# A hybrid decoder block on eight cores: one load of x, the table behind unit 1, map 0 inside the last group's columns

## What was changed

x is loaded by one DMA and not by two halves; the small load that touched unit 0 on ScalarE's queue and its wait are gone, and g1 is first on that queue. The rest of the table is issued behind unit 1 and not ahead of it; ScalarE waits for it after its first sigmoid, and VectorE makes its reciprocals of the counts after the first u. The waking matmuls go from 9, 6, 4 to 12, 4, 4. On TensorE the map of group 0 stands ahead of the last of the eight k tiles of group 3's columns, and ScalarE scales map 0 ahead of the copy of group 3, and map 3 ahead of loading the silu table. The low part of the last down unit's second half is made in two tiles with a semaphore for the first, and the last pass is split in the same way.

```diff
--- before.py
+++ after.py
@@ -89,7 +89,7 @@
 TAP_PAIRS = (TAPS + 1) // 2
 ACT_PART, PART = 6, 12
 POOL_TAPS = ((ACT_TAPS, ACT_TAPS + PART - ACT_PART, 2), (ACT_TAPS + PART - ACT_PART, TAPS - 1, 2), (TAPS - 1, TAPS, 1))
-WARM_UP = (9, 6, 4)
+WARM_UP = (12, 4, 4)
 
 
 def hybrid_block(nc, x_t, table, pool_w, final_g, units, out):
@@ -167,7 +167,6 @@
         fin_rstd = sb("fin_rstd", [P, 1])
         y = sb("y", [P, D])
         fin_g = sb("fin_g", [P, D])
-        touched = sb("touched", [P, KT])
 
         bank = [ctx.enter_context(nc.psum_tensor(f"bank{n}", [P, BANK], F32)) for n in range(8)]
 
@@ -184,9 +183,8 @@
         WARM_BANK, MS_BANK, LN_MEAN_BANK, LN_VAR_BANK, MS2_BANK = 6, 7, 6, 7, 5
         DOWN_BANK, FVALUE_BANK, TURNED_BANK, FGATE_BANK = (0, 1), (2, 3), (4, 5), (6, 7)
 
-        x_loaded = [sem(f"x_loaded{h}") for h in range(2)]
+        x_loaded = sem("x_loaded")
         g1_loaded = sem("g1_loaded")
-        units_touched = sem("units_touched")
         table_loaded = sem("table_loaded")
         pool_w_loaded = sem("pool_w_loaded")
         final_g_loaded = sem("final_g_loaded")
@@ -248,6 +246,7 @@
         first_half_lo = sem("first_half_lo")
         down_lo = sem("down_lo")
         bank0_lo = sem("bank0_lo")
+        last_tile_lo = sem("last_tile_lo")
         fgate_done = sem("fgate_done")
         fvalue_done = sem("fvalue_done")
         value_copied = sem("value_copied")
@@ -320,11 +319,11 @@
         @block.sync
         def _(sp):
 
-            for h in range(2):
-                sp.dma_start(x[:, halves(h), :], x_t[:, halves(h), :]).then_inc(x_loaded[h], 16)
+            sp.dma_start(x[:, :, :], x_t).then_inc(x_loaded, 16)
             sp.dma_start(ring[:, 0, :], units[0]).then_inc(unit_loaded[0], 16)
-            sp.dma_start(par[:, KT:TABLE], table[:, KT:TABLE]).then_inc(table_loaded, 16)
             for n in LOAD_ORDER:
+                if n == 2:
+                    sp.dma_start(par[:, KT:TABLE], table[:, KT:TABLE]).then_inc(table_loaded, 16)
                 if n == U_OUT_B:
                     sp.dma_start(pw[:, :, :], pool_w).then_inc(pool_w_loaded, 16)
                 if n >= RING:
@@ -337,7 +336,6 @@
                 first = BANK + h * HALF_BANK
                 sp.wait_ge(y1_ready, h + 1)
                 sp.dma_start(out[:, first:first + HALF_BANK], y[:, first:first + HALF_BANK]).then_inc(stored, 16)
-            sp.wait_ge(units_touched, 16)
             sp.wait_ge(stored, 3 * 16)
 
         @block.gpsimd
@@ -413,12 +411,11 @@
                 nc.scalar.activation(w_hi[:, s % SPLIT, :], ring[:, n % RING, :], ACT.Copy).then_inc(unit_hi, 1)
 
 
-            act.dma_start(touched[:, :], units[0, :, 0:KT]).then_inc(units_touched, 16)
             act.dma_start(par[:, 0:KT], table[:, 0:KT]).then_inc(g1_loaded, 16)
             act.wait_ge(made, 1)
             load_functions(ACT.Sqrt)
             for h in range(2):
-                act.wait_ge(x_loaded[h], 16)
+                act.wait_ge(x_loaded, 16)
                 nc.scalar.activation(sq[:, halves(h), :], x[:, halves(h), :], ACT.Square).then_inc(x_squared, 1)
             act.wait_ge(ms_done, 1)
             nc.scalar.activation(std1[:, :], bank[MS_BANK][:, 0:NX], ACT.Sqrt,
@@ -432,9 +429,9 @@
                                      ACT.Copy).then_inc(b_copied, 1)
 
 
-            act.wait_ge(table_loaded, 16)
             act.wait_ge(gate0_scaled, 1)
             nc.scalar.activation(sig[:, 0, :], gate0[:, :], ACT.Sigmoid).then_inc(sig_done, 1)
+            act.wait_ge(table_loaded, 16)
             for j in range(CT):
                 act.wait_ge(u_done, j + 1)
                 if j >= 2:
@@ -464,8 +461,8 @@
                                      scale=col("pool_scale", g)).then_inc(yb_ready, 1)
 
 
+            map_scale(0)
             b_copy(3)
-            map_scale(0)
             load_functions(ACT.Sqrt)
             map_scale(1)
             for h in range(2):
@@ -476,8 +473,8 @@
             act.wait_ge(ln_var_done, 1)
             nc.scalar.activation(ln_std[:, :], bank[LN_VAR_BANK][:, 0:N1], ACT.Sqrt,
                                  bias=eps[:, 0:1]).then_inc(ln_std_done, 1)
+            map_scale(3)
             load_functions(ACT.Silu)
-            map_scale(3)
             for j in range(CT):
                 act.wait_ge(z_done, j // 2 + 1)
                 nc.scalar.activation(mixed[:, j, :], z[:, j, :], ACT.Silu, scale=col("ln_g", j),
@@ -561,7 +558,7 @@
                 nc.vector.tensor_tensor(sq_sum[:, 2 * h:2 * h + 2, :], sq[:, 4 * h:4 * h + 2, :],
                                         sq[:, 4 * h + 2:4 * h + 4, :], ALU.add).then_inc(sq_added, 1)
                 dve.wait_ge(g1_loaded, 16)
-                dve.wait_ge(x_loaded[h], 16)
+                dve.wait_ge(x_loaded, 16)
                 nc.vector.tensor_tensor(xg[:, halves(h), :], x[:, halves(h), :],
                                         col("g1", h * half, half).unsqueeze(2).broadcast_to([P, half, NX]),
                                         ALU.mult).then_inc(x_scaled, 1)
@@ -573,10 +570,6 @@
                 nc.vector.tensor_tensor(xn[:, halves(h), :], xg[:, halves(h), :],
                                         rstd1[:, :].unsqueeze(1).broadcast_to([P, half, NX]),
                                         ALU.mult).then_inc(xn_ready, 1)
-            dve.wait_ge(table_loaded, 16)
-            dve.wait_ge(made, MADE)
-            nc.vector.reciprocal(inv_count[:, :, 0:EDGE], col("counts", 0, CT * EDGE).rearrange(
-                "p (g e) -> p g e", g=CT)).then_inc(count_made, 1)
 
 
             dve.wait_ge(gate_proj, 1)
@@ -587,6 +580,10 @@
             dve.wait_ge(u0_done, 1)
             dve.wait_ge(value_proj, 1)
             nc.vector.tensor_tensor(u[:, 0, :], bank[VALUE_BANK[0]][:, 0:NX], u0[:, :], ALU.mult).then_inc(u_done, 1)
+            dve.wait_ge(table_loaded, 16)
+            dve.wait_ge(made, MADE)
+            nc.vector.reciprocal(inv_count[:, :, 0:EDGE], col("counts", 0, CT * EDGE).rearrange(
+                "p (g e) -> p g e", g=CT)).then_inc(count_made, 1)
 
             def gated(j):
 
@@ -701,6 +698,17 @@
                                     ALU.mult).then_inc(rstd2_ready, 1)
             dve.wait_ge(rstd2_ready, 1)
 
+            def last_lo_tile(a):
+
+                i, part = PAIRS - 1, slice(a * D + BANK, (a + 1) * D)
+                n, s = UNIT_OF["down", i], SPLIT_OF["down", i]
+                dve.wait_ge(*loaded(n))
+                dve.wait_ge(unit_hi, s + 1)
+                dve.wait_ge(*split_read(s - SPLIT))
+                nc.vector.tensor_tensor(w_lo[:, s % SPLIT, part], ring[:, n % RING, part],
+                                        w_hi[:, s % SPLIT, part].bitcast(F32),
+                                        ALU.subtract).then_inc(down_lo if a else last_tile_lo, 1)
+
             def lo_half(i, h):
 
                 n, s = UNIT_OF["down", i], SPLIT_OF["down", i]
@@ -758,9 +766,13 @@
                                         ALU.subtract).then_inc(gv_ready, 1)
                 if i not in HALVED:
                     lo_part("down", i)
-                elif i != PAIRS - 2:
+                elif i == 0:
                     lo_half(i, 0)
                     lo_half(i, 1)
+                elif i == PAIRS - 1:
+                    lo_half(i, 0)
+                    last_lo_tile(0)
+                    last_lo_tile(1)
 
             dve.wait_ge(fsq_done, 1)
             nc.vector.tensor_scalar(fin_bias[:, :], half_ms[:, 0:1], EPS, None, ALU.add).then_inc(fin_bias_made, 1)
@@ -800,10 +812,10 @@
 
             warm_up(WARM_UP[2])
 
-            def columns(w, tile, into, tokens, ready, src):
+            def columns(w, tile, into, tokens, ready, src, some=range(KT)):
 
                 cols = w.rearrange("p (a k n) -> p a k n", a=2, k=KT)[:, tile, :, :]
-                for k in range(KT):
+                for k in some:
                     pe.wait_ge(ready, k // half + 1)
                     mm = nc.tensor.matmul(into, cols[:, k, :], src[:, k, NX - tokens:NX], start=k == 0,
                                           stop=k == KT - 1)
@@ -819,10 +831,12 @@
                 columns(w, 0, bank[GATE_BANK[j % 2]][:, 0:NX], NX, ready, src).then_inc(gate_proj, 1)
                 columns(w, 1, bank[VALUE_BANK[j % 2]][:, 0:NX], NX, ready, src).then_inc(value_proj, 1)
 
-            def group_columns(n):
+            def group_columns(n, some=range(KT)):
                 g = GROUP_ORDER[n]
-                columns(unit(U_B + n // 2), n % 2, bank[B_BANK[g]][:, NB_FIRST[g]:NB], NB - NB_FIRST[g], xn_ready,
-                        xn).then_inc(b_proj, 1)
+                mm = columns(unit(U_B + n // 2), n % 2, bank[B_BANK[g]][:, NB_FIRST[g]:NB], NB - NB_FIRST[g],
+                             xn_ready, xn, some)
+                if some[-1] == KT - 1:
+                    mm.then_inc(b_proj, 1)
 
             def group_map(n):
 
@@ -861,9 +875,11 @@
 
 
 
-            for n in range(CT):
```

(11 more changed lines are left out.)

## The computation

```python
def reference(x, norm_mix_g, w_in, conv_a_w, conv_a_b, ln_a_g, ln_a_b, pool_w,
              pool_scale, w_out, norm_ffn_g, w_up, conv_f_w, conv_f_b, w_down, norm_final_g):
    for l in range(DEPTH):                        # DEPTH 1, D_MODEL 1024, D_CONV 512, D_FF 2816
        h = _rmsnorm(x, norm_mix_g[l])
        proj = h @ w_in[l]
        a_val, a_gate, b_in = jnp.split(proj, [D_CONV, 2 * D_CONV], axis=-1)
        ya = _conformer_conv_mixer(a_val, a_gate, conv_a_w[l], conv_a_b[l], ln_a_g[l], ln_a_b[l])
        yb = _multiscale_pool_mixer(b_in, pool_w[l], pool_scale[l])
        x = x + jnp.concatenate([ya, yb], axis=-1) @ w_out[l]
        h = _rmsnorm(x, norm_ffn_g[l])
        gate, val = jnp.split(h @ w_up[l], 2, axis=-1)
        gate = _causal_dwconv(gate, conv_f_w[l], conv_f_b[l])
        x = x + (jax.nn.silu(gate) * val) @ w_down[l]
    return _rmsnorm(x, norm_final_g)
```

## Baseline

| | before |
|---|---|
| median of 3 runs | 167.19 us (166.56 to 167.44) |
| profiled execution | 166.52 us, span of its slowest core 164.7 us |
| TensorE matmul busy | 155.8 us (95%) |
| VectorE busy | 122.2 us (74%) |
| ScalarE busy | 99.6 us (61%) |
| GpSimd busy | 25.1 us (15%) |
| DMA, SyncE's queue | 46.95 MB, 86.0% of the 16 engines' span |
| spans of the cores | 163.1 to 164.7 us |
| granted TensorE clock, mean of a core | 0.989 to 0.998 |

### Its profile

How to read it: one execution, slowest core, us unless ns; L and a number is a source line. 1 busy time by engine, 2 the same in 40 slices (tenths; PEclk the granted TensorE clock), 3 DMA queues, 4 the chain that set the end, 5 groups by cost and what they waited for, 6 DMA issues and landing times.

```text
span 164.7 us, 3023 instructions; the slowest of 8 cores (163.1 to 164.7 us)
## 1 busy us (share of the span) xinstructions
PE 155.8 (95%) x1158; PEld 147.5 (90%) x1158; DVE 122.2 (74%) x175; ACT 99.6 (61%) x177; POOL 25.1 (15%) x38
## 2 busy tenths in 40 slices
PE   7988999998999999999999999999999999999970
PEld 7878999998899999989898999999898999989740
DVE  0384499998526797979798888978788887938972
ACT  3342999957776877547292927466382737567541
POOL 3001888899200000000000000000000000000000
PEclk9999999999999999999999999999999999999999
DMA  5899999999999999999999999999999999820003
GB/s 129 205 291 310 340 352 303 342 340 324 340 332 326 334 342 324 348 346 300 370 324 316 344 344 346 322 338 358 320 336 354 326 338 316 289 107 2 0 0 127
DMA packets 7645, 47.41 MB, mean 288 GB/s; under 512 B 1104, under 2 KB 1488, under 8 KB 2128
## 3 DMA queue, kind: packets, MB, share of 16 engines
q1 hardware_dynamic: 7200, 46.95, 86.0%
q10 hardware_dynamic: 432, 0.27, 0.6%
HBM read 46.70 MB, written 0.52 MB: 287 GB/s over the span
## 4 chain that ended last, share of the span: by engine, by line
PE 61%; DMA 26%; DVE 5%; issue 3%; ACT 2%; SPq 1%; DVEq 0%; ACTq 0%
DMA ring<-units 26%; PE bank L907 22%; PE bank L901 13%; PE bank L808 13%; PE bank L848 9%; PE bank L964 2%; DVE w_lo L661 1%; ACT w_hi L413 1%; DVE taps L735 1%; DVE w_lo L714 1%; PE bank L933 1%; PE bank L838 1%; PE bank L986 1%; SPq L324 0%; ACT xn L543 0%
## 5 line engine op out<-in xcount | busy, mean ns | idle before, releaser
L413 ACT ACTIVATE w_hi<-ring 128x2048 fp32r<-128x2048 f32 x22 | 41.8, 1901 | 3.0 <-DMA ring<-units 3.0
L661 DVE TENSOR_TENSOR w_lo<-ring,w_hi 128x2048 fp32r<-128x2048 f32 x18 | 41.0, 2290 | 3.0 <-ACT w_hi L413 2.8
L901 PE MATMUL bank<-xg,ring 128*128 128x130 f32 x352 | 41.1, 275 | 0.0
L901 PEld LDWEIGHTS bank<-xg,ring 128*128 128x128 f32 x352 | 40.3, 191 | 0.1
L907 PE MATMUL bank<-w_hi,x_hi 128*128 128x256 f32 x88 | 24.9, 283 | 0.0
L907 PE MATMUL bank<-w_hi,x_lo 128*128 128x256 f32 x88 | 24.6, 280 | 0.0
L907 PE MATMUL bank<-w_lo,x_hi 128*128 128x256 f32 x88 | 24.6, 279 | 0.0
L524 ACT ACTIVATE taps<-gate,par 128x128 f32<-128x128 f32 x22 | 9.7, 487 | 23.1 <-DVE gate L725 23.1
L808 PE MATMUL bank<-xn,ring 128*128 128x160 f32 (+3 forms) x160 | 20.9, 293 | 0.5 <-DMA ring<-units 0.5
L808 PEld LDWEIGHTS bank<-xn,ring 128*128 128x128 f32 x160 | 20.7, 190 | 0.8 <-DMA ring<-units 0.8
L735 DVE SCALAR_TENSOR_TENSOR taps<-gate,par,taps 128x128 f32<-128x128 f32 x44 | 13.1, 348 | 8.4 <-ACT taps L524 8.4
(11 more groups left out here) (99 smaller groups left out, 174.0 us busy)
## 6 DMA issues: line engine op xcount, KB each, us to landing
ring<-units SPq DMA_DIRECT2D x43, 1024.0 KB, 25.5
x<-x_t SPq DMA_DIRECT2D x2, 320.0 KB, 4.8
fin_g<-final_g SPq DMA_DIRECT2D x1, 512.0 KB, 23.8
pw<-pool_w SPq DMA_DIRECT2D x1, 256.0 KB, 24.4
out<-y SPq DMA_DIRECT2D x2, 128.0 KB, 2.4
out<-y ACTq DMA_DIRECT2D x1, 256.0 KB, 2.4
par<-table SPq DMA_DIRECT2D x1, 155.0 KB, 10.1
touched<-units ACTq DMA_DIRECT2D x1, 4.0 KB, 3.6
```

Of the source, the lines that this page charges most:

```text
L413: nc.scalar.activation(w_hi[:, s % SPLIT, :], ring[:, n % RING, :], ACT.Copy).then_inc(unit_hi, 1)
L661: nc.vector.tensor_tensor(w_lo[:, s % SPLIT, :], ring[:, n % RING, :], w_hi[:, s % SPLIT, :].bitcast(F32), ALU.subtract).then_inc(value_lo ...
L901: mm = nc.tensor.matmul(pair_of(FGATE_BANK[i % 2], N1)[:, t, :], w[:, t, k, :], x1g[:, k, :], start=k == 0, stop=k == KT - 1)
```

## Measured

Slower: a run takes 1.2% more time than it did.

| | before | changed |
|---|---|---|
| median | 167.19 us (166.56 to 167.84, 5 runs) | 169.06 us (168.13 to 169.76, 5 runs) |
| ratio | | 1.0116, 95% interval 1.0076 to 1.0156 |
| profiled execution | 166.52 us | 168.49 us |
| spans of the cores | 163.1 to 164.7 us | 162.2 to 166.7 us |
| granted TensorE clock, mean of a core | 0.989 to 0.998 | 0.973 to 1.0 |

The change makes the kernel 1.2% slower (1.9 us). In the last comparison of the experiments, 11 of the 19 executions of the kernel before took 187.7 to 188.5 us, with two neighbouring cores at a clock of 0.83 to 0.84, and its ratios go by the other eight (166.26 to 168.61 us).

The account below looks back on a forecast made before the run. It took the late down unit's landing (145.35 us) and the ScalarE and VectorE run behind it to bound the end. Transfers' 0.5 us and the last low part's 0.1 us gave 0.6 to 0.7 off 167.19: 166.5 us, range 165.4 to 167.4.

Parts of the forecast that it names:

- The strongest way to the other side: At the start, one load of x and a later table delay the mean chain 1 us: 168.1 us; slower 0.08.
- The touching load and one x issue away: At the start, fewer small packets and issues: transfers gain 0.5 us, unit 0 comes 0.2 to 0.4 us sooner on TensorE.
- Most of TensorE's gain is not on the path: Near the end, ScalarE waits until 145.35 us for a down unit, so most of TensorE's 1.2 to 1.5 us is hidden.
- 0.5 us for unit 1 and 0.5 us in the middle: On TensorE: 0.5 us from the table no longer between units 0 and 1, 0.5 us from maps 0 and 3.
- The sum, 0.6 to 0.7 us off: Whole kernel: 0.5 us from transfers at their start and some 0.1 us at the end, off 167.19 us.
- The 0.1 us for the last low part in two tiles: At the kernel's end, making the last low part in two tiles was to save some 0.1 us.

Follow-up runs that it names:

- the last comparison of the experiments: Changed kernel again, and with 18 waking matmuls at the start instead of 12, each against the kernel before: 168.34 us, ratio 1.0069; 166.30 us, ratio 0.9953.

## Afterwards

### Why the prediction was wrong

I forecast 166.5 us, 0.7 us less than before; measured were 169.06 us, 1.9 us more, outside the range of 165.4 to 167.4.

**The main cause.** x in one load brings nothing to the kernel until all of x is there. In two halves the first had landed by 3.9 to 4.5 us and gave TensorE its first mean-square matmuls and the waking matmuls between them; in one load x landed at 5.3 to 7.3 us, TensorE ran out of waking matmuls at 5.5 to 6.5 us, and stood idle 0.5 to 3.15 us. On the four cores of the profiled execution where it stood 2.15 us or longer, the granted clock fell to 0.50, that is from 2.4 to 1.2 GHz, and came back between 11 and 15 us. The matmuls of the first unit of weights, unit 0, began at 12.9 to 14.3 us there, and at 9.9 to 10.4 us on the others. With x in two halves (and the old count of waking matmuls) and all else of the change kept, the kernel took 0.9954 of the time before (0.9935 to 0.9973). With x still in one load and only 6 waking matmuls more, it took 166.30 us where the changed kernel took 168.34 on the same chip. So 2.0 us are the clock's. On top of that comes the mean square that waits for x: it began 1.7 us later on a core with a late x than on one with an early x. Its price for the kernel is small: the changed kernel stood at 1.0116 and 1.0069 of the time before in two comparisons, with x in halves at 0.9954, so one load of x costs 1.9 to 2.7 us, and by this estimate, from ratios of different chips, at most some 0.7 us of it are not the clock's. Against both stands what the rest of the change gains, 0.76 us with x in halves.

The Trainium skill, TensorE: Matmul & The Clock Gate, section "What's actually happening", puts it as "the default state is throttled, and activity releases the throttle"; the traces agree, cores left idle fell to 0.50, and cores kept busy longer by 6 more waking matmuls, with x just as late, stayed at 1.0.

Point by point:

- *"The strongest way to the other side": x as one load holds back the squares and the mean chain starts 1 us late, 168.1 us.* This is the step that failed: the right edit and the wrong price. The sum of the forecast had no term for the later x, and the rival that had one priced a delay of 1 us, at a chance of 0.08 for slower, and left out what TensorE does while it waits. In its place the runs showed idle TensorE, a halved clock and unit 0 at 14.3 us on the slowest core, 3.3 us behind the latest core before; 2.0 us of the kernel's time went with the clock. The gap could be read off ahead of the run, though not that the clock would fall in it. The timeline of the kernel before, core 5, has 9 waking matmuls (18 entries) ending at 5.3 us and the squares of x's second half starting at 7.4 us, on all cores at 5.1 to 7.4; the sum of the squares came 1.4 us behind their start, so with 12 waking matmuls, ending at 5.9 or 6.7 us by whether the 3 more took 0.11 or 0.23 us an entry, the late cores (squares at 6.7 to 7.4 us) had a gap of 1.4 to 2.9 us:

```profile
1.06 4.21 PE L788 MATMUL bank<-waking 128*128 128x128 f32 x18 [1.06 <-DVE waking L558]
7.36 0.74 ACT L422 ACTIVATE sq<-x 128x640 f32<-128x640 f32 x1 [2.10 <-DMA x<-x_t]
```

- *The touching load and one x issue away, so the transfers gain 0.5 us at their start, and unit 0 comes 0.2 to 0.4 us sooner.* Not shown. x was complete at 5.1 to 7.4 us before and at 5.3 to 7.3 us after. Where TensorE waited for unit 0 it came at 9.7 to 10.7 us with x in halves and the touching load away, and at 9.8 to 10.4 us on the same chip with the start as before. What did gain is g1, the first columns of the parameter table: it held VectorE 0.2 to 1.9 us before and no longer after. With x in one load in the kernel before and nothing else changed, g1 landed at 9.3 to 11.0 us, and the time was 169.51 us and not 166.01.
- *Most of TensorE's gain is not on the path, as the landing of the next to last down unit sets the end.* Wrong. I took core 2, the one core of eight with that unit as late as 145.35 us; TensorE waited 0.2 us behind it even there. With the old start and only the later edits, TensorE's two waits in the middle shrank and the kernel took 0.45 us less (0.9973, interval 0.9960 to 0.9986); there a core that got the unit at 144.34 us took no longer from unit 0 on than the rest. In the changed kernel ScalarE waited 2.50 us for that unit on core 2 and not at all on core 4, and from unit 0 to the end they took 152.45 and 152.4 us. In both kernels a core's time is the start of unit 0 plus nearly a constant, 153.1 to 154.0 us before and 152.3 to 152.5 us after, and a late unit 1 adds to it.
- *0.5 us for unit 1 and 0.5 us in the middle.* Right in size. The wait for unit 1 (0.54 us on core 2 before) is gone; with the table still ahead of unit 1 and the later edits alone, two cores waited 0.94 and 1.01 us for it. Of 0.51 and 0.27 us in the middle one of 0.26 us is left. The time from unit 0 to the end fell by 0.7 to 1.5 us.
- *The sum, 0.6 to 0.7 us off.* It is near what the change gives with x in halves, 0.76 us of 166.01, but by luck and not for the reason given, since TensorE's own gain is what comes through there. The 0.1 us for the last low part in two tiles was not measured by itself.

Left open: why some cores get x 2 us later than others. Which cores these are changes from one execution to the next (0, 3, 4, 7 in one, 1, 2, 5, 7 in another), in the kernel before too. The touching load was not tried away by itself with x in halves and all else as before, nor x in halves with 12, 4, 4 waking matmuls.

### What to carry to other kernels

A load in parts does not only bring the data sooner, it also gives the engine behind it work in the gap; before merging loads, write down when the engine's last piece of work ends and when the merged load lands on the slowest core, not on the median one, and fill what lies between with waking matmuls (6 more took 2.0 us off here; with 14 more the kernel stood at 1.0055 of the time before, since the waking matmuls then outlasted the wait). In a kernel whose slowest core sets the time, look at the first 10 us of every core. And a chain of waits read on one core says what bound that core: before it is called the bound of the kernel, see whether the other cores' ends follow the same landing.

### What the runs showed of the hardware that I had not expected

- The clock fell behind short idle stretches. In the two traces of the changed kernel it went from 1.0 to 0.50 on the eight cores where TensorE had stood 2.15 to 3.15 us, and on none of the eight where it had stood 1.5 us or less. That is no rule: in the kernel before with x in one load, core 6 fell to 0.50 behind 2.09 us and core 5 did not behind 2.10, and on cores 1 and 3 the recorded clock stayed at 1.00 behind 2.95 and 3.78 us.
- The granted clock in the records starts at 1.00, but the first waking matmuls do not run at it: 18 entries took 4.21 us, 0.23 each, and later ones 0.11 to 0.13. On some cores where TensorE stood idle behind them, the next ones were still at the slow rate, and that happened with x in halves too (2.74 us for 12 entries on one core). In the kernel before with x in one load, core 3's clock reads 1.00 all through its start, yet 12 waking entries took 2.77 us where core 5 took 1.50. From the timeline of core 3:

```profile
9.04 1.40 PE L796 MATMUL bank<-sq_sum,mean_d 128*128 128x160 f32 x4 [3.78 <-DVE sq_sum L560]
10.24 2.77 PE L787 MATMUL bank<-waking 128*128 128x128 f32 x12
```

The duration of a known matmul is the better witness.

- 4 KB can land later than 640 KB: in that kernel x, issued at 0.7 us, was there at 4.9 to 7.6 us, and g1, issued at 1.2 us, at 9.3 to 11.0 us.
